# A state-space scan's phases on ScalarE and GpSimd, and the rotated halves added by VectorE instead of TensorE

### What does this kernel compute?

```
u = h @ w_in
ab = exp(a * dt)
bu = einsum('blgc,gpc->blgp', u, bb)
x[t] = ab * x[t-1] + bu[t]
y = real(einsum('blgp,gcp->blgc', x, c)) + d * u
z = gelu(y) * sigmoid(gelu(y) @ w_glu + b_glu)
out = z @ w_out
```

### What does the change do?

- GpSimd keeps s5_phases for duos 0 and 1. For duos 2 to 15 a new function, fine_phases, computes iotaf * th_hi, subtracts the whole turns, adds iotaf * th_lo and clamps; it works on both pairs at once where it can, and it waits for the whole turns (whole_ok).
- ScalarE computes these whole turns (whole_turns): two activations with the magic constant as bias, one that takes the constant off again. whole_turns(2) is put behind despread(7), the copy of a part of the modulation, and each whole_turns(i + 1) ahead of table(i). From duo 2 on the tables wait for GpSimd (turn_r) and no longer for VectorE (phase_r). The high part hi(c + 6) stays between table(2) and table(3).
- VectorE's loop has no phase any more. After the rotation it waits for its three instructions and adds rot_b to rot_a in SBUF (w_ok). The scans read rot_a.
- TensorE's identity products are gone, and PSUM banks 4 and 5 are not used for them.
- A constant column holds MAGIC (one more memset at the start), and a semaphore of the relative bias is shared with another of that function (rel_in in place of vrev_kept).

```
 TensorE, s5
-                    if 0 <= i < DUOS:
-                        pe.wait_ge(bu_rot, i + 1)
-                        s = i % 2
-                        pe.matmul(ps[:, 4 + s, :], ident[:, :], rot_a[:, s, :], start=True, stop=False)
-                        pe.matmul(ps[:, 4 + s, :], ident[:, :], rot_b[:, s, :], start=False, stop=True).then_inc(w_ps, 1)
 ScalarE, s5
-                    act.wait_ge(phase_r, i + 1)
+                    if i < 2:
+                        act.wait_ge(phase_r, i + 1)
+                    else:
+                        act.wait_ge(turn_r, i + 1)
...
+                def whole_turns(i):
+                    for pp in range(2):
+                        q = 2 * i + pp
+                        steps.did(act.activation(ph[:, i % 2, 1, pp * P:(pp + 1) * P], iotaf, ACT.Identity, scale=th[:, q:q + 1], bias=magic))
+                    steps.settle()
+                    act.activation(ph[:, i % 2, 1, :], ph[:, i % 2, 1, :], ACT.Copy, bias=-MAGIC).then_inc(whole_ok, 1)
...
                 despread(7)
+                whole_turns(2)
                 for i in range(2, DUOS):
-                    if i == 3:
+                    if i < DUOS - 1:
+                        whole_turns(i + 1)
+                    table(i)
+                    if i == 2:
                         hi(c + 6)
-                    table(i)
 VectorE, s5
-                    if 0 < i < DUOS - 2:
-                        phase(i + 2)
...
-                        dve.tensor_tensor(duo(rot_a[:, s, :]), bu, both(cos), ALU.mult)
-                        dve.tensor_tensor(b[:, :, 0, :], bu[:, :, 1, :], each(sin), ALU.mult)
+                        steps.did(dve.tensor_tensor(duo(rot_a[:, s, :]), bu, both(cos), ALU.mult))
+                        steps.did(dve.tensor_tensor(b[:, :, 0, :], bu[:, :, 1, :], each(sin), ALU.mult))
                         dve.scalar_tensor_tensor(b[:, :, 1, :], bu[:, :, 0, :], -1.0, each(sin), ALU.mult, ALU.mult).then_inc(bu_rot, 1)
-                    if i == 0:
-                        phase(2)
+                        steps.settle()
+                        dve.wait_ge(bu_rot, i + 1)
+                        dve.tensor_tensor(rot_a[:, s, :], rot_a[:, s, :], rot_b[:, s, :], ALU.add).then_inc(w_ok, 1)
                     if i >= 1:
...
-                        dve.wait_ge(w_ps, e + 1)
+                        dve.wait_ge(w_ok, e + 1)
...
-                                                                 ps[:, 4 + s, n:n + P], 0.0, ALU.mult, ALU.add))
+                                                                 rot_a[:, s, n:n + P], 0.0, ALU.mult, ALU.add))
 GpSimd
+            def fine_phases(duos):
+                for i in duos:
+                    r, k = ph[:, i % 2, 0, :], ph[:, i % 2, 1, :]
+                    halves = [slice(pp * P, (pp + 1) * P) for pp in range(2)]
+                    pool.wait_ge(table_ok, i - 1)
+                    for pp, c in enumerate(halves):
+                        steps.did(TS(r[:, c], iotaf, th_hi[:, 2 * i + pp:2 * i + pp + 1], 0.0, ALU.mult, ALU.add))
+                    steps.settle()
+                    pool.wait_ge(whole_ok, i - 1)
+                    do(TT(r, r, k, ALU.subtract))
+                    for pp, c in enumerate(halves):
+                        steps.did(TS(k[:, c], iotaf, th_lo[:, 2 * i + pp:2 * i + pp + 1], 0.0, ALU.mult, ALU.add))
+                    steps.settle()
+                    do(TT(r, k, r, ALU.add))
+                    TS(r, r, 0.5, -0.5, ALU.min, ALU.max).then_inc(turn_r, 1)
...
-            s5_phases(range(2, DUOS))
+            fine_phases(range(2, DUOS))
```

More of the change, by code:

```diff
@@ L281, in build_program @@
         vrev_store = nc.dram_tensor("vrev_store", (HEADS, 384), F32, kind="Internal").ap()
-        vrev_kept = sem("vrev_kept")
         bias_store = nc.dram_tensor("bias_store", (HEADS, P * 386), F32, kind="Internal").ap()
@@ L294, in build_program @@
         ssq, rsq, root, val = col(8), col(8), col(8), col(8)
-        eps_ln, eps_rms, eps_rms4 = col(1), col(1), col(1)
+        eps_ln, eps_rms, eps_rms4, magic = col(1), col(1), col(1), col(1)
         newton, recip = col(2), col(2)
@@ L344, in build_program @@
         s5_kept, s5_loaded = [sem(f"s5_kept{i}") for i in range(4)], sem("s5_loaded")
-        bu_ps, bu_rot, w_ps = sem("bu_ps"), sem("bu_rot"), sem("w_ps")
-        turn_r = sem("turn_r")
+        bu_ps, bu_rot, w_ok = sem("bu_ps"), sem("bu_rot"), sem("w_ok")
+        turn_r, whole_ok = sem("turn_r"), sem("whole_ok")
         phase_r, table_ok, x_rot, x_used, y_ok = sem("phase_r"), sem("table_ok"), sem("x_rot"), sem("x_used"), sem("y_ok")
@@ L2557, in _ @@
             steps.did(pool.memset(ones[:, :], 1.0))
-            for e, value in ((eps_ln, 1e-5), (eps_rms, 1e-6), (eps_rms4, 4e-6)):
+            for e, value in ((eps_ln, 1e-5), (eps_rms, 1e-6), (eps_rms4, 4e-6), (magic, MAGIC)):
                 steps.did(pool.memset(e, value))
@@ L2678, in relative_bias @@
                 do(pool.memset(vrev[:, L:], NEG))
-                pool.dma_start(vrev_store, vrev).then_inc(vrev_kept, 16)
-                pool.wait_ge(vrev_kept, 16)
+                pool.dma_start(vrev_store, vrev).then_inc(rel_in, 16)
+                pool.wait_ge(rel_in, 32)
                 pool.dma_start(bias_store[:, 0:P * 385].rearrange("h (q m) -> h q m", m=385)[:, :, 0:384],
```

### What does the profiler show before the change?

One profiled execution on the slowest core, in us unless ns is written; L12 is line 12 of the kernel. 1 busy time (PEld: TensorE's weight loads), 2 busy tenths in 40 slices (PEclk: granted clock), 3 DMA queues, 4 the chain that ended last, 5 costly groups with the idle time before them and its releaser, 6 DMA issues.

```text
span 1714.9 us, 21421 instructions
## 1 busy us (share of the span) xinstructions
PE 1631.4 (95%) x8701; PEld 1342.3 (78%) x8701; DVE 1148.4 (67%) x1343; ACT 821.5 (48%) x1079; POOL 177.9 (10%) x296
## 2 busy tenths in 40 slices
PE   7889999998999999999999989999999999899998
PEld 3656798875687899878887868888788888678887
DVE  5889788888978765665447986444754556764554
ACT  3563554634344444454346855344644444754433
POOL 4520110047510300000000100000000000000000
PEclk9879999998999999999999989999999999999999
DMA  9838699761065676545654545555555655255552
GB/s 309 319 132 309 221 327 337 263 251 51 2 248 177 206 231 221 191 152 183 223 195 165 201 138 187 183 194 172 199 179 186 194 183 188 98 171 190 180 196 74
DMA packets 157387, 335.51 MB, mean 196 GB/s; under 512 B 18213, under 2 KB 58637, under 8 KB 156138
## 3 DMA queue, kind: packets, MB, share of 16 engines
q1 hardware_dynamic: 146598, 293.65, 50.3%
q0 software_dynamic: 9696, 37.29, 6.0%
q10 hardware_dynamic: 996, 3.20, 0.5%
HBM read 328.86 MB, written 6.83 MB: 196 GB/s over the span
## 4 chain that ended last, share of the span: by engine, by line
PE 73%; DVE 15%; ACT 4%; issue 4%; DMA 3%; POOL 1%; SPq 1%; DVEq 0%; ACTq 0%
PE ps L690 23%; PE ps L692 23%; PE ps L691 23%; DVE wlo L1880 3%; PE ps L781 2%; ACT whi L1307 1%; DMA operands<-in_mod_mix_w 1%; DVE work L2345 1%; DMA raw<-in_mlp_w 1%; PE ps L775 1%; DVE xlo L1885 1%; DVE mod L2311 0%; DVE B L2013 0%; DVE B L2012 0%; DMA gain_bias<-in_ln_mix_b 0%
## 5 line engine op out<-in xcount | busy, mean ns | idle before, releaser
L1880 DVE TENSOR_TENSOR wlo<-raw,whi 128x2048 fp32r<-128x2048 f32 (+2 forms) x247 | 562.2, 2290 | 250.5 <-ACT whi L1307 249.4
L1307 ACT ACTIVATE whi<-raw 128x2048 fp32r<-128x2048 f32 (+2 forms) x244 | 462.1, 1908 | 282.6 <-PE ps L692 190.1
L690 PE MATMUL ps<-whi,xhi 128*128 128x512 f32 (+2 forms) x1052 | 401.6, 382 | 18.8 <-DVE xlo L1885 17.2
L692 PE MATMUL ps<-whi,xlo 128*128 128x512 f32 (+2 forms) x1052 | 397.0, 377 | 0.0
L691 PE MATMUL ps<-wlo,xhi 128*128 128x512 f32 (+2 forms) x1052 | 396.7, 377 | 0.0
L690 PE MATMUL ps<-whi,hhi 128*128 128x512 f32 x736 | 294.1, 400 | 8.5 <-DVE wlo L1880 6.4
L691 PE MATMUL ps<-wlo,hhi 128*128 128x512 f32 x736 | 288.2, 392 | 0.0
L692 PE MATMUL ps<-whi,hlo 128*128 128x512 f32 x736 | 288.1, 391 | 0.0
L690 PEld LDWEIGHTS ps<-whi,xhi 128*128 128x128 f32 x1052 | 199.3, 189 | 57.3 <-DVE xlo L1885 20.9
L692 PEld LDWEIGHTS ps<-whi,xlo 128*128 128x128 f32 x1052 | 199.1, 189 | 36.6
L691 PEld LDWEIGHTS ps<-wlo,xhi 128*128 128x128 f32 x1052 | 199.5, 190 | 34.7
(11 more groups left out here) (393 smaller groups left out, 1651.7 us busy)
## 6 DMA issues: line engine op xcount, KB each, us to landing
raw<-in_mlp_w SPq DMA_DIRECT2D x64, 1024.0 KB, 5.8
raw<-in_ffn_w_gate SPq DMA_DIRECT2D x44, 1024.0 KB, 5.1
raw<-in_ffn_w_up SPq DMA_DIRECT2D x44, 1024.0 KB, 5.1
raw<-in_ffn_w_down SPq DMA_DIRECT2D x44, 1024.0 KB, 4.9
mod<-in_mod_ffn_w POOLq DMA_DIRECT2D x16, 1024.0 KB, 7.0
mod<-in_mod_mix_w POOLq DMA_DIRECT2D x12, 1024.0 KB, 6.4
operands<-in_mod_mix_w SPq DMA_DIRECT2D x8, 1024.0 KB, 8.9
raw<-in_lru_w_in SPq DMA_DIRECT2D x8, 1024.0 KB, 5.2
```

The source lines that it names most:

```text
L690: pe.matmul(o, lh, rh, start=start, stop=False)
L692: return pe.matmul(o, ll, rh, start=False, stop=stop)
L1307: act.activation(whi[:, c % SPL, 0:n], raw[:, c % RAW, 0:n], ACT.Copy).then_inc(hi_done, 1)
L1880: dve.tensor_tensor(wlo[:, c % RAW, 0:n], raw[:, c % RAW, 0:n], whi[:, c % SPL, 0:n].bitcast(F32), ALU.subtract).then_inc(lo_done, 1)
```

### How fast was the old version?

| | us |
|---|---|
| median of three runs | 1720.79 |
| the three runs | 1719.64 to 1723.27 |
| the profiled execution's own time | 1716.63 |
| its span in the trace | 1714.9 |
| TensorE busy | 1631.4 (95%) |
| VectorE busy | 1148.4 (67%) |
| ScalarE busy | 821.5 (48%) |
| GpSimd busy | 177.9 (10%) |

### What was predicted before the run?

VectorE's instruction list was taken to bound the S5 scan; -15.0 (phase), +11.7 (add) and +6.3 (collisions) gave +3.0 us, 1723.8 against the median 1720.79, called 1724. The range ran from 1717.5 to 1732.

### Faster or slower?

The edit cost 0.62% of the run time.

The changed kernel takes 1732.22 us, median of four runs (1730.61 to 1733.68), against 1720.71 for the kernel before on the same chip; the ratio is 1.0062, 95% interval 1.0046 to 1.0077, so about 10.7 us slower (the two medians lie 11.5 us apart). The forecast was slower by 3 us, with 1732 as the high end of its range: the sign held, the size was off by more than a factor of three.

The account below looks back on a forecast made before the run.

Parts of the forecast that it names:

- Phase off VectorE, today's collisions, head (-15.0): S5 scan: 14 phases save 12.0 us, today's GpSimd disturbance 2.2, two idle times at the head 0.8.
- the forecast without collisions: S5 scan: the sum of terms if VectorE and GpSimd never collide, -3.3 us.
- Add (+11.7): VectorE in the scan loop: 16 SBUF adds at 0.73 us each, including about 0.12 waiting for the rotation.
- Scan from SBUF, taken as no dearer: VectorE's scans: reading their input from SBUF was taken to cost the same as from PSUM.
- The port (+6.3): VectorE's two-SBUF-input operations colliding with GpSimd in the scan: 0.45 us a duo over 14 duos.
- The 15 us bound: Upper bound of the collision term: everything GpSimd holds always meets VectorE, 1.1 us in each of 14 duos.
- the low clock's price: Rival: TensorE at half clock paces the scan, 9 us, plus 1 to 2 for GLU: +10, 1731; chance 0.16.
- the sum's own upper bound for the collisions, +12: S5 scan: the summed terms with the collision term at its upper bound, +12 us.
- GpSimd's list and the tables: GpSimd's list 3.6 us a duo alone, against 3.7; tables run one or two duos ahead, hiding the longer hand-over.
- GpSimd would become the bound: Rival: collisions stretch GpSimd's list to 6.2 us a duo, VectorE waits for tables: +9, 1730; chance 0.11.
- The clock, costed at nothing: TensorE in the scan without identity products: a possible fall of its granted clock was put at zero.
- Shut out for its length (+21): Rival: each GpSimd operation shuts VectorE out for its length, 1.7 us a duo: +21, 1742; chance 0.03.

Follow-up runs that it names:

- kernel 5: The changed kernel with the rotation's second half and the sum in PSUM, the scans reading PSUM: ratio 1.0028, scan 86.85 us.
- kernel 6: The changed kernel with the sum and the scans' output in PSUM, y products all in one bank: 1721.07 us, ratio 1.001, scan 83.95 us.
- kernel 1: The changed kernel without GpSimd's phase arithmetic for duos 2 to 15 (stale phases, two-column clamp kept): ratio 0.9978, scan 83.43 us.
- kernel 9: The changed kernel with each of GpSimd's 256-column tensor_tensors cut into two of 128: ratio 1.0037, scan 92.72 us.
- kernel 2: The changed kernel with two idle identity products a duo put back on TensorE: ratio 1.0062, scan 94.22 us.

### Why was the prediction right in sign and wrong in size?

- **Phase off VectorE, today's collisions, head (-15.0).** They carried. Without GpSimd the scan was 83.43 against 85.3, -1.9, or -2.5 without the 0.66 of waits; the forecast without collisions was -3.3. Both idle times at the head are gone: the first scan starts 4.13 us after the first rotation, which is two rotations and two adds, before 5.22.
- **Add (+11.7).** Undersized by 1.1. In an undisturbed duo it starts 0.52 after the start of the rotation's last instruction (476.51 to 477.03), where the next instruction came after 0.33 before (438.80 to 439.13): 0.19 for the wait, not 0.12. With 0.61 to the next start that is 0.80, 16 times 12.8.
- **Scan from SBUF, taken as no dearer.** Held: 1.36 undisturbed against 1.35 from PSUM in kernel 5.
- **The port (+6.3): the step that failed.** It measured 12.1, or 12.4 without the waits. Two things in it were wrong. I scaled the sum of what GpSimd holds down to 60%, because today's rows showed half of what the sum gave; unscaled it was 0.74 a duo, 10.4 in all. And I gave each operation a hold by its width: 0.09 for a multiplication, 0.2 for the clamp, 0.29 for a tensor_tensor. Measured alone, 56 multiplications cost 1.0 us and 14 clamps 1.2, while the wide list cost 10.9: a tensor_tensor costs some 0.35 on average over all 28, and up to 0.56 (an add of 1.25) where it meets. The row from which I took the price, 0.09 beside a multiplication, was a price of the cheap kind. The 15 us bound held. With the measured terms: -15.0 + 12.8 + 12.4 + 0.35 (the one wait) = +10.5, against the scan's own +10.2. That the time still lies at the high end of the range is luck: that end was set by the low clock's price; the sum's own upper bound for the collisions, +12, happens to lie near it.
- **GpSimd's list and the tables.** The list is 3.6 alone, as forecast (427.04 to 430.69 in kernel 6); VectorE never waited for a table, as its idle times show. That GpSimd would become the bound didn't happen.
- **The clock, costed at nothing.** Wrong, at next to no price here. It did stay low for 10 and 20 us at a time, which I had put at 16% together with its price, but the rival's second half failed: VectorE waited 0.35 us for it, and with the clock raised the time was the same. The price was hidden by the collisions and small without them: 0.66 us of waits in kernel 1, 1.6 in kernel 6, and in six of the profiles a clock of 0.66 to 0.74 from 5 to 10 us behind the scan (not in the changed kernel's).
- **Shut out for its length (+21).** The mechanism was the nearest to what happened. Where a tensor_tensor of GpSimd was ahead, VectorE was shut out for all that was left of it but 0.14 us. The size was not: a multiplication cost 0.13 us at most, and often nothing. The Trainium skill (SBUF — State Buffer, section Who interferes with whom) has whoever issues first hold the pair for its whole instruction. Behind a tensor_tensor that is near (0.48 of the 0.61 us left); behind the multiplication that began at 441.14 it is not (nothing of 0.51), and the measurement decides.

### What carries over to other kernels?

Work moved to GpSimd is not free because GpSimd is idle: look at how many SBUF inputs VectorE has meanwhile, and count GpSimd's tensor_tensors, not its busy time. Where VectorE's operands can lie in PSUM, the collision goes, and the same work on GpSimd cost nothing here (scan 83.95 with its whole list, 83.43 with GpSimd idle, 95.5 with the operands in SBUF). When a calibration on the kernel before rests on one kind of instruction, it is no scale for another: keep the unscaled sum in the forecast.

### What was not expected of the hardware?

- A GpSimd tensor_scalar of 128 columns with one tile as input hardly delays VectorE (1.0 us for 56) and is delayed itself (0.38 to 1.10 us); a tensor_tensor of 0.72 delays VectorE by up to 0.56. Why the first mostly gives way where the second doesn't stays open.
- What VectorE loses behind a GpSimd instruction can be read from two records: the time left of it less some 0.14 us (0.48 of 0.61, 0.56 of 0.70, 0.15 of 0.29, 0.11 of 0.24). Why 0.14, and why a held-up multiplication (0.51 left) took nothing, no run shows.
- The most that one GpSimd instruction cost a VectorE instruction in these traces is 0.15 us for a multiplication of 128 columns, 0.21 for a clamp of 256, 0.29 for a tensor_tensor of 128 (kernel 9) and 0.57 for one of 256 (kernel 2). That goes with the columns that GpSimd reads, of one tile or of two; it is what the traces show and was not tested by itself.
- At half clock the first sum by identity products, at the head of the scan, kept VectorE waiting 2.62 us in the kernels with the phases alone; in the kernel before that wait was hidden by two phases, 0.39 being all that showed.
